# Blocks 1 and 2 of a hybrid SSD kernel: x transposed by VectorE and DMAs inside SBUF in place of TensorE

**Profiler page.** One profiled execution on the slowest core, in us unless ns is written; L12 is line 12 of the kernel. 1 busy time (PEld: TensorE's weight loads), 2 busy tenths in 40 slices (PEclk: granted clock), 3 DMA queues, 4 the chain that ended last, 5 costly groups with the idle time before them and its releaser, 6 DMA issues.

```text
span 866.1 us, 13720 instructions; the slowest of 8 cores (862.3 to 866.1 us)
## 1 busy us (share of the span) xinstructions
PE 842.0 (97%) x5122; PEld 721.0 (83%) x5122; DVE 622.9 (72%) x1118; ACT 508.9 (59%) x754; POOL 295.0 (34%) x350
## 2 busy tenths in 40 slices
PE   5999999999999999999999999999999999999996
PEld 4778878888887888887887889888898989999884
DVE  4868998656977756987759748847964847756565
ACT  6586665775655776656655565646365535455464
POOL 2737881000320000220136418824960896000001
PEclk9999999999999999999999999999999999999999
DMA  8776557777555787554573763682465345675652
GB/s 271 225 235 182 159 164 227 222 250 208 156 147 161 199 284 186 159 161 137 143 203 110 220 179 100 174 286 88 129 220 177 120 147 170 180 250 191 192 172 73
DMA packets 50898, 157.19 MB, mean 181 GB/s; under 512 B 4848, under 2 KB 13456, under 8 KB 50832
## 3 DMA queue, kind: packets, MB, share of 16 engines
q1 hardware_dynamic: 48480, 148.94, 57.5%
q10 hardware_dynamic: 2352, 7.37, 2.7%
HBM read 144.72 MB, written 11.57 MB: 180 GB/s over the span
## 4 chain that ended last, share of the span: by engine, by line
PE 82%; DVE 8%; ACT 4%; issue 2%; DMA 2%; SPq 0%; ACTq 0%; DVEq 0%
PE bank L1423 25%; PE bank L1425 24%; PE bank L1424 24%; PE bank L1588 3%; DVE conv_out L1182 2%; DMA w_again<-in_units 1%; DMA xin<-in_x 1%; DVE m L1252 1%; PE bank L1622 1%; PE bank L1651 1%; PE bank L1535 1%; PE bank L1640 1%; ACT conv_out L889 1%; ACT L895 1%; ACT cbuf L888 1%
## 5 line engine op out<-in xcount | busy, mean ns | idle before, releaser
L1423 PE MATMUL bank<-h_hi,w_hi 128*128 128x512 f32 (+2 forms) x920 | 336.1, 365 | 2.2 <-ACT zps L960 1.8
L1425 PE MATMUL bank<-h_hi,w_lo 128*128 128x512 f32 (+2 forms) x920 | 329.5, 358 | 0.0
L1424 PE MATMUL bank<-h_lo,w_hi 128*128 128x512 f32 (+2 forms) x920 | 328.7, 357 | 0.0
L753 POOL TENSOR_TENSOR w_lo<-w_raw,w_hi 128x256 fp32r<-128x256 f32 x288 | 247.4, 892 | 205.0 <-ACT w_hi L799 204.9
L1423 PEld LDWEIGHTS bank<-h_hi,w_hi 128*128 128x128 f32 x920 | 174.3, 190 | 28.3 <-ACT zps L960 2.0
L1425 PEld LDWEIGHTS bank<-h_hi,w_lo 128*128 128x128 f32 x920 | 174.2, 189 | 25.7
L1424 PEld LDWEIGHTS bank<-h_lo,w_hi 128*128 128x128 f32 x920 | 174.6, 190 | 22.6
L1182 DVE SCALAR_TENSOR_TENSOR conv_out<-cbuf,par,conv_out 128x512 f32<-128x512 f32 x160 | 128.5, 803 | 69.6 <-ACT conv_out L889 64.2
L799 ACT ACTIVATE w_hi<-w_raw 128x1024 fp32r<-128x1024 f32 x114 | 119.8, 1056 | 63.6 <-DMA w_raw<-in_units 59.4
L762 POOL TENSOR_TENSOR h_lo<-xch,h_hi 128x256 fp32r<-128x256 f32 x48 | 42.2, 899 | 236.4 <-ACT h_hi L834 236.4
L895 ACT ACTIVATE conv_out<-conv_out,par 128x512 f32<-128x512 f32 x80 | 57.7, 722 | 91.1 <-DVE conv_out L1186 90.8
(11 more groups left out here) (236 smaller groups left out, 1247.1 us busy)
## 6 DMA issues: line engine op xcount, KB each, us to landing
w_raw<-in_units SPq DMA_DIRECT2D x114, 512.0 KB, 3.7
w_again<-in_units SPq DMA_DIRECT2D x60, 512.0 KB, 4.9
w_lo<-lo_scratch SPq DMA_DIRECT2D x60, 512.0 KB, 6.1
lo_scratch<-w_lo SPq DMA_DIRECT2D x20, 512.0 KB, 6.0
xch<-in_x_channels SPq DMA_DIRECT2D x12, 512.0 KB, 7.7
xrows<-in_x ACTq DMA_DIRECT2D x12, 512.0 KB, 7.6
m<-acs_scratch SPq DMA_DIRECT2D x8, 512.0 KB, 9.8
xin<-in_x SPq DMA_DIRECT2D x4, 512.0 KB, 7.6
```

Source lines behind the costliest of these rows:

```text
L753: last = pool.tensor_tensor(w_lo[s][:, part], w_raw[s][:, part], w_hi[s][:, part].bitcast(F32), ALU.subtract)
L1423: pe.matmul(dst, lh, rh, start=start, stop=False)
L1424: pe.matmul(dst, lh, rl, start=False, stop=False)
L1425: return pe.matmul(dst, ll, rh, start=False, stop=stop)
```

**Old kernel.**

- median of 3 runs: 868.13 us (867.84 to 870.53)
- the profiled execution: 867.9 us, span of the slowest core 866.1 us (cores 862.3 to 866.1 us)
- TensorE matmul (PE) busy: 842.0 us, 97% of the span
- VectorE (DVE) busy: 622.9 us, 72%
- ScalarE (ACT) busy: 508.9 us, 59%
- GpSimd (POOL) busy: 295.0 us, 34%
- granted TensorE clock: 0.994 to 0.997 on the eight cores
- DMA: 157.19 MB, mean 181 GB/s
- chain that ended last: PE 82%, DVE 8%, ACT 4%, issue 2%, DMA 2%

**Computes.**

```python
h = rms_norm(x, norm_g[i])
proj = h @ w_in[i]
z, xbc, dt_raw, u, z_pool, g_a, g_b = jnp.split(proj, split_idx, axis=-1)
xbc = jax.nn.silu(causal_depthwise_conv(xbc, conv_w[i], conv_b[i]))   # 4 taps
x_ssm, b_ssm, c_ssm = jnp.split(xbc, ..., axis=-1)
dt = jax.nn.softplus(dt_raw + dt_bias[i])
y_a = ssd_chunked(x_ssm, dt, a_neg, b_ssm, c_ssm)
# inside ssd_chunked, the states that this change is about (chunks of 128 tokens):
#   states = einsum("bclgn,bclgep->bcgepn", bc, xdt * decay_to_end)
#   h = h * chunk_decay + states          (4 groups, 8 heads of 64 channels each, 128 states)
# then: D skip, SiLU(z) gate, group norm, pooling branch, gated merge, output projection,
# residual, per-layer embedding, final norm
```

**Modification.** In blocks 1 and 2 alone the four x tiles of a group no longer go through TensorE. VectorE transposes each in 32x32 blocks from one SBUF tile to another (xt). When all four are there, 16 DMAs of 64 KB bring the blocks to their partitions inside SBUF (xp, which shares its place with xdd_lo), in four parts; then VectorE scales each part in place and ScalarE and VectorE split it as before. The channels of a state's columns come in another order, which the add into the state undoes by its access pattern. The state matmuls of such a group stand at the sixth unit behind its last instead of the fourth. Beside that: the three columns of halo that the conv carries from block to block are loaded and stored by ScalarE, in two buffers, where VectorE had copied them (in blocks 0 to 2); the dt series is cut in two stages and, in blocks 0 to 2 of the schedule, sits by other units; the norm of the next block's x sits by other units for blocks 2 and 3; some tiles have other places in SBUF.

```diff
--- before.py
+++ after.py
@@ -74,6 +74,8 @@
 TURN_A = ("project", "a", "zp", "u", "ga", "gb")
 TURN_B = ("tr", "cb", "y_diag")
 STRIP = 32
+TURNS = T // STRIP
+BLOCKS_IN = P // STRIP
 STATE_BANK = (4, 5)
 Y_OFF_BANK = (4, 5)
 X_BANKS = tuple(range(KT))
@@ -91,6 +93,14 @@
 GATE_BANK = ((6, 7), (4, 5))
 
 
+NORM_SLOTS = (7, 9, 10, 10, 11, 11, 14, 14)
+
+
+def turned_by_vector(b):
+
+    return 0 < b < LAST
+
+
 def make_schedule():
 
     slots = []
@@ -130,16 +140,21 @@
         put_before(s[4], ("x_square", b, 2))
         put_before(s[5], ("x_square", b, 3), ("x_root", b), ("x_factor", b))
         put_before(s[6], ("x_spread", b))
-        for k in range(KT):
-            put_before(s[7 + k], ("x_norm", b, k))
-            put(s[7 + k], ("x_parts", b, k))
+        for k, at in enumerate(NORM_SLOTS if b > 1 else range(7, 7 + KT)):
+            put_before(s[at], ("x_norm", b, k))
+            put(s[at], ("x_parts", b, k))
         put(s[15], ("dt_mm", b))
         put(s[16], ("dt_abs", b))
-        put_before(s[17], ("dt_series", b))
-        put_before(s[18 if b == LAST else 19], ("dt_sum", b), ("dt_weight", b))
+        if b == LAST:
+            put_before(s[17], ("dt_series", b), ("dt_rate", b))
+            put_before(s[18], ("dt_sum", b), ("dt_weight", b))
+        else:
+            put_before(("project", b, 0, "B"), ("dt_series", b))
+            put_before(("project", b, 0, 0), ("dt_rate", b))
+            put_before(("project", b, 0, GT - 1), ("dt_sum", b), ("dt_weight", b))
     first = [("project", 0, 0, t) for t in ("B",) + X_TILES]
     put_before(first[0], ("heads",), ("wdt",))
-    put(first[0], ("dt_mm", 0), ("dt_abs", 0), ("dt_series", 0))
+    put(first[0], ("dt_mm", 0), ("dt_abs", 0), ("dt_series", 0), ("dt_rate", 0))
     put(first[2], ("inv",))
     put_before(first[3], ("dt_sum", 0), ("dt_weight", 0))
     put(("project", LAST - 1, GROUPS - 1, GT - 1), ("acs_tr",), ("acs_out",))
@@ -199,21 +214,45 @@
         if i + LEAD < len(slots):
             order.append(("split", i + LEAD))
         order += due.get((i, "silu"), []) + due.get((i, "group state"), []) + due.get((i, "tr"), [])
+        order += due.get((i, "turn"), [])
         if slot[0] == "project":
             _, b, g, t = slot
             order.append(("conv", b, g, t))
             due[i + 1, "silu"] = [("silu", b, g, t)]
-            due[i + 2, "tr"] = [("cb", g) if t == "C" else ("tr", b, g, t)]
-            if b < LAST:
-                due[i + 2, "parts"] = [("bt_parts", b, g) if t == "B" else ("xdd_parts", b, g, t)]
+            if not turned_by_vector(b) or t == "B":
+                due[i + 2, "tr"] = [("cb", g) if t == "C" else ("tr", b, g, t)]
+            if b < LAST and t == "B":
+                due.setdefault((i + 4 if b else i + 2, "parts"), []).append(("bt_parts", b, g))
+            elif b == 0:
+                due[i + 2, "parts"] = [("xdd_parts", b, g, t)]
                 if t == GT - 1:
                     due[i + 4, "group state"] = [("state_mm", b, g, t), ("state", b, g)]
+            elif b < LAST:
+                if (b, g) == (1, 0) or t == GT - 1:
+                    due.setdefault((i + 1, "turn"), []).append(("turn", b, g, t))
+                elif t == GT - 2:
+                    due[i + 2, "turn"] = [("turn", b, g, t)]
+                else:
+                    due.setdefault((i + 3 - t, "parts"), []).append(("turn", b, g, t))
+                if t == GT - 1:
+                    for a in range(BLOCKS_IN):
+                        due.setdefault((i + 6 + a // 2, "turn_out"), []).append(("turn_out", b, g, a))
+                    for n in range(2):
+                        pair = (2 * n, 2 * n + 1)
+                        due.setdefault((i + 3 + n, "turn"), []).extend([("xdd_scale", b, g, a) for a in pair])
+                        due.setdefault((i + 3 + n, "parts"), []).extend([("xdd_parts", b, g, a) for a in pair])
+                    due[i + 6, "group state"] = [("state_mm", b, g, t)]
+                    if (b, g) == (LAST - 1, GROUPS - 1):
+                        due[i + 6, "group state"].append(("state", b, g))
+                    else:
+                        due.setdefault((i + 7, "parts"), []).append(("state", b, g))
             elif t in X_TILES:
                 due[i + 3, "state"] = [("state_mm", b, g, t)]
                 if t == GT - 1:
                     due[i + 3, "state"].append(("state", b, g))
         elif slot[0] in consumer:
             order.append((consumer[slot[0]],) + slot[1:])
+        order += due.get((i, "turn_out"), [])
         order += due.get((i, "parts"), []) + due.get((i, "state"), []) + after.get(slot, [])
     return order
 
@@ -369,20 +410,29 @@
+        xt = sb("xt", [P, TURNS, GT, STRIP], at=bt_at)
...
+        xp = sb("xp", [P, NC, GC], at=own_at + 8 * KB)
...
-        conv_halo = sb("conv_halo", [P, GROUPS, 1 + GT, TAPS - 1])
+        conv_halo = sb("conv_halo", [P, 2, GROUPS, 1 + GT, TAPS - 1])
@@ -477,6 +524,8 @@
         lo_loaded = [sig(f"lo_loaded{s}", [u for u in UNITS if again(u) and UNIT[u] % RING == s], 16)
                      for s in range(RING)]
         x_in = [sig(f"x_in{c}", BLOCKS, 16) for c in range(NC)]
+        turn_in = [sig(f"turn_in{a}", [s[:2] for s in stages("turn_out") if s[2] == a], 16 * BLOCKS_IN)
+                   for a in range(BLOCKS_IN)]
         acs_out = semaphore("acs_out")
         rows_in = [sig(f"rows_in{s}", GS[s::2], 16 * OC) for s in range(2)]
         mix_in = sig("mix_in", GS, 16)
...
@@ -705,6 +763,16 @@
                         src = acs_dram[g * HG:(g + 1) * HG, chunk(c)]
                         sp.dma_start(m[g % 2][:, c], src.partition_broadcast(P))\
                             .then_inc(rows_in[g % 2].sem, 16)
+                elif kind == "turn_out":
+
+                    b, g, a = args
+                    if a == 0:
+                        sp.wait_ge(turned.sem, turned.at(b, g, GT - 1))
+                        if group_before(b, g, 1):
+                            sp.wait_ge(state_psum.sem, state_psum.at(*group_before(b, g, 1), GT - 1))
+                    src = xt[strip(a)].rearrange("p (c r) t i -> p c r (t i)", r=BLOCKS_IN)
+                    for r in range(BLOCKS_IN):
+                        sp.dma_start(xp[strip(r), :, chunk(a)], src[:, :, r]).then_inc(turn_in[a].sem, 16)
                 elif kind == "x2_load":
 
                     sp.wait_ge(unit_done.sem, unit_done.at("a", GROUPS - 1, 0))
@@ -882,10 +950,18 @@
                     else:
                         before = n - CONV_SLOTS
                         if before >= 0 and CONVS[before][2] != "C":
-                            act.wait_ge(tr_psum.sem, tr_psum.at(*CONVS[before]))
+                            done = turned if turned_by_vector(CONVS[before][0]) and CONVS[before][2] != "B" else tr_psum
+                            act.wait_ge(done.sem, done.at(*CONVS[before]))
                             if CONVS[before][2] == "B" and CONVS[before][0] == LAST:
                                 act.wait_ge(cb_psum.sem, cb_psum.at(CONVS[before][1]))
+                        if n == 0:
+                            act.wait_ge(consts, N_CONSTS)
+                        old, halo = (conv_halo[:, n, g, 0 if t == "B" else 1 + t] for n in ((b + 1) % 2, b % 2))
+                        if b < LAST:
+                            act.activation(buf[:, 0:TAPS - 1], old, ACT.Copy)
                         act.activation(buf[:, TAPS - 1:], src[:], ACT.Copy)
+                        if b < LAST:
+                            act.activation(halo, src[:, T - TAPS + 1:T], ACT.Copy)
                         act.activation(dst[:], src[:], ACT.Copy, scale=tap[TAPS - 1])\
                             .then_inc(cbuf_full.sem, 1)
                 elif kind == "silu":
@@ -901,15 +977,21 @@
                         act.wait_ge(state_psum.sem, state_psum.at(*group_before(b, g, 2), GT - 1))
                     act.activation(bt_hi[g % 2][:], bank[BANK["tr", b, g, "B"]][:], ACT.Copy).then_inc(bt_hi_done.sem, 1)
                 elif kind == "xdd_parts":
-                    b, g, t = args
-                    act.wait_ge(xdd_full.sem, xdd_full.at(b, g, t))
-                    if t == 0 and group_before(b, g, 1):
+                    b, g, a = args
+                    done, src = xdd_scaled, xp[:, :, chunk(a)]
+                    if b == 0:
+                        done, src = xdd_full, by_chunk(xdd[X_TRS.index(args) % 2])
+                    act.wait_ge(done.sem, done.at(b, g, a))
+                    if a == 0 and group_before(b, g, 1):
                         act.wait_ge(state_psum.sem, state_psum.at(*group_before(b, g, 1), GT - 1))
-                    act.activation(xdd_hi[:, :, chunk(t)], by_chunk(xdd[X_TRS.index(args) % 2]), ACT.Copy)\
+                    act.activation(xdd_hi[:, :, chunk(a)], src, ACT.Copy)\
                         .then_inc(xdd_hi_done.sem, 1)
                 elif kind == "tr" and args[0] == LAST and args[2] == "B":
```

(102 more changed lines are left out.)

**Estimate beforehand.** The prediction took TensorE to set the time in blocks 1 and 2: 868.1 us before, less 14.1 for transposes removed, plus 1.5 for waiting, gives 855.5 us, with 852 to 864 as the range.

**After the run.** The kernel needs nearly the same time, 0.46% more.

The kernel got slower: the ratio to the kernel before is 1.0046, 95% interval 1.0036 to 1.0055. The kernel before takes 868.06 us (median of 19), so the changed one stands at 872.1 us; 855.5 was forecast, with 852 to 864 as the range. The ratio leaves out executions with cores at a lowered clock; with them the plain median of the changed kernel is 886.7 us. The profiled execution took 873.52 us, with spans of 860.5 to 871.6 us.

What follows compares the result with a forecast made beforehand.

Steps and rivals of the forecast that it cites:

- What TensorE saves: Blocks 1 and 2: 32 x transposes leave TensorE at 0.44 us each, 14.1 us, all of it on the path.
- The costs of the new instructions: Blocks 1 and 2: VectorE's 128x512 transposes at 0.6 to 1.3 us each, ScalarE's tiny copies at 0.2 us each.
- The step that failed: Blocks 1 and 2: VectorE at about 108 of 126 us and ScalarE stay below TensorE, so nothing there is on the path.
- the term for waiting: A little waiting where x is loaded and at the block's ends, put at 1.5 us.
- The risk that the forecast named: Small packets saturate the DMA queues, TensorE stalls some 2.2 us in each of 8 groups, 873 us; slower given 0.08.
- The DMA share: Blocks 1 and 2: DMAs inside SBUF add 8 MB; queues go from 0.68 and 0.66 of their time to 0.85 to 0.95.

**Why the prediction was wrong: the path ran through engines that the averages showed idle.**

**What TensorE saves was right.** The forecast took the four transposes of a tile at 0.44 us on the chain and 32 tiles, 14.1 us in all. TensorE lost 128 matmuls, the transposes' share of the chain in block 1 fell from 6.4% to 1.9%, and the pieces that are left are 0.44 us long.

**The costs of the new instructions were right.** VectorE's transposes were put at 0.6 to 1.3 us and take 0.685; the halo copies on ScalarE (the three columns that the conv carries from block to block) were put at 0.2 us and take 0.16 to 0.19. The Trainium skill, "VectorE: DVE Perf Modes", section "The three transpose paths", says that VectorE transposes 32x32 blocks only, never a whole 128x128; the trace agrees in that 16 DMAs a group (128 in all, 64 KB each) must carry the blocks to their partitions behind 0.685 us of transposing.

**The step that failed is the one that said nothing of the moved work is on the path**, because VectorE stays at about 108 of 126 us and ScalarE below TensorE, with 1.5 us as the term for waiting. Both loads came out as said, VectorE's at 91.9 and 99.0 of 133 us in blocks 1 and 2 and ScalarE's at 88.3 and 87.5, and the waits came all the same. On the slowest core TensorE stands for 5.8 us between 66 us and the last dt product of block 2 (0.1 before) and for 13.2 us from there to the first y_diag product of block 3 (1.5 before), 17.4 us more in all, where 1.5 was put. The granted clock over the second stretch fell from 1.00 to 0.95: it was 1.2 GHz from 460.3 to 470.5 us, from within the wait of 8.2 us (457.7 to 465.9 us) until 4.6 us behind it, and those 4.6 us at half clock cost some 2 us more by my estimate. These 19 to 20 us, against 14.1 saved and 1.5 put for waiting, are why 855.5 us was forecast and 872.1 measured. The Trainium skill, "TensorE: Matmul & The Clock Gate", Part 1, says that the throttled state is the default and activity releases it; the trace agrees, the fall comes in TensorE's longest standing in that stretch, and the clock is back some time after products run again.

**The main cause: the last groups of block 2 whose x VectorE transposes (turned groups) run into block 3, where x and block 3's weights come late at the same time and VectorE has no slack for its new work.** The stretch from the last dt product to the first y_diag product took 83.6 us before and 95.7 us after; 81.4 was due. That is 14.3 us lost; the part ahead of it lost 7.4 (4.5 us shorter where 11.9 were due) and the part behind it gained 2.1 (before, the clock was at 1.2 GHz for 3.4 us around 488 us; now it isn't), which together make the 19.6 us between the 14.1 us saved and the span that is 5.5 us longer. With block 1 alone turned, TensorE stood for 1.6 us in that stretch, as before the change, and it was 84.0 and 85.2 us long on the two cores read; with the transposes all back on TensorE and the other changes kept, 83.5 us. So the turned groups of block 2 are what makes the stretch long. How it comes about is in the trace: x of the last group was transposed at 428.4 us, its 16 DMAs were issued by 442.8 us, and VectorE stood for 6.3 us for them. ScalarE stood for 6.5 us for a weight of block 3, issued from the same queue between the two halves of the row. Then VectorE had convs, splits, the mask work of block 3 (16 passes that prepare its decay matrices) and the add of the last group's state in one row without a gap until 465.8 us, with a product of TensorE waiting for the bank that this state is read from. Before, the state was added by 447.8 us, 10.7 us ahead of that product; VectorE has 71.4 us to do in the stretch now and had 63.6.

**No single repair brought that stretch back.** With the last group alone back on TensorE it was still 90.3 us, as TensorE then waited 5.5 us for the group ahead. With all the DMAs inside SBUF issued by GpSimd, ScalarE no longer waited for the weight, but VectorE still waited 5.6 to 6.7 us for x, and the stretch was 97.0 us. With half of them issued by GpSimd (and the mask work put behind the state) VectorE no longer waited for x, but ScalarE waited up to 8.1 us for the weight and VectorE for ScalarE's copy behind it, and the stretch was 94.2 us. With the mask work put behind the state alone the wait for the state fell from 8.2 to 3.1 us, the stretch was 94.4 us, and the time stayed: 1.0044 times the kernel before, 1.0046 for the change as it was. A kernel with x and the weights on time together was not run, so that the two waits are the whole of the loss there is argued from the traces, not shown by a time.

**What moved the time moved it ahead of that stretch.** Half of the DMAs on a second queue, on top of the moved mask work, gave 867.95 us, 0.9992 times the kernel before and 4.5 us less than without; the 120 halo copies of the first three blocks back on VectorE gave 876.33 us, 1.0090, some 4 us more than with them on ScalarE. By the median of the cores the first of these reached the last dt product 1.7 us sooner and the stretch behind stayed as long (92.7 us, 92.8 without); the second reached it 1.8 us later, with a stretch of 95.0 us (94.3). The traces, one execution each, show only 1 to 2 us of the difference in time, but none of it in the stretch into block 3 for the second queue. Ahead of it, x sooner or less work on VectorE does help.

**The risk that the forecast named was not the one that came.** It was full DMA queues, 873 us, near the measured time but by another way. The DMA share rose from 0.68 and 0.66 to 0.79 and 0.80, below the 0.85 to 0.95 expected. The forecast had no term for issuing a DMA at all, and that costs: the 16 of the last group took SyncE 11.4 us (5.10 and 6.34 for 8 each), 0.64 us each at best, and with 32 KB in place of 64 an issue took 0.69 us. Cut into twice as many, with the same bytes, they brought the kernel to 1.0496 times the kernel before, with TensorE waiting 17.3 us for x inside the blocks. The changed kernel itself has no time on that chip; elsewhere it is at 1.0046, so the cut costs some 4.5% by my estimate. No run took the bytes away, so what the traffic itself costs isn't shown. The Trainium skill, "DMA: Bandwidth & Descriptors", section "Measured (HBM→SBUF, 128 partitions, SWDGE, issued from GpSimd)", has a rule that transfers under 64 KB are descriptor-dominated. The DMAs here come from another queue and stay inside SBUF, and no run shows what their descriptors cost; what the trace shows of the 32 KB pieces is the time of the queue that issues them, 0.69 us each.

**What stays open.** Of the 5.8 us of standing ahead of the last dt product, 5.6 are waits for a PSUM bank that ScalarE was still reading; ahead of one of them ScalarE had waited for VectorE's scaled x and VectorE for the DMAs. The other changes may be 1 to 2 us of it: with the transposes back on TensorE the last dt product came at 394.2 us, 392.3 before by the median. How the rest divides between the latency of the round trip and VectorE's load was not told apart, and neither was it in the stretch into block 3. The kernel with block 1 alone turned has no time from a chip with its full clock, so that it would beat the kernel before is not shown.

**What to carry to other kernels.**

When work is moved from the bottleneck to engines with 25% idle time, follow one unit of it through all its steps, with the issue of every DMA as a step, and compare the last step with the consumer that comes next, above all at the boundary to a phase with other work; the average over the phase doesn't show that deadline. Price a DMA that is split in many by the number of issues on its queue, and look at what stands behind it in that queue: here it was the next phase's weight. When a long wait appears, moving the work ahead of it is a test: if the wait shrinks and the time stays, as here, the place in the order was not the whole cause. And when two waits end at nearly the same time, taking one away can show nothing; look in the trace of each trial for the other.

**What the runs showed of the hardware.**

- A 32x32-block transpose of 128x512 float32 on VectorE took 685 ns, the same as the scaling of a tile of that size in SBUF (688 ns).
- A DMA inside SBUF took SyncE 0.64 to 0.79 us to issue at 64 KB and 0.69 us at 32 KB, back to back; GpSimd 0.54 us at 64 KB (8.65 us for 16).
